# Experts' last block multiplied into the sum on chip, with a shorter router, in a two-layer hybrid inference step on one core

### Which function is being tuned?

```python
y_p = y_p + gt_p * o_p
...
moe = (moe_w_grp[i], moe_b_grp[i], moe_w_exp[i], moe_b_exp[i], moe_w1[i], moe_w3[i], moe_w2[i])
y_p = y_p + gt2_p * hier_moe(modulate(y_p, norm_ffn[i], sh2_p, sc2_p), *moe)

def hier_moe(x, w_grp, b_grp, w_exp, b_exp, w1, w3, w2):
    pg = softmax(xt @ w_grp + b_grp)                     # 4 groups
    p_sel, g_sel = top_k(pg, 1)
    le = (xt @ w_exp + b_exp).reshape(-1, 4, 4)          # 4 experts in each
    le_g = le[chosen group]
    vals, idx = top_k(softmax(le_g), 2)
    wts = p_sel * vals / sum(vals)
    gate = one_hot(g_sel * 4 + idx) weighted by wts
    hid = silu(xt @ w1[e]) * (xt @ w3[e])                # D_EXPERT = 256
    y = sum over e of (hid * gate[e]) @ w2[e]
```

### What does the change do?

The rows of the last block (block 15, step 13) don't go to HBM any more. At the start of the experts VectorE cuts each token's weight for that block out of `weight` and builds a 64 x 384 matrix `by_row` that holds it at the row's place (it uses `where` and `in_pos`, kept from the router). After the last step TensorE multiplies the block's result by `by_row` into all eight banks of PSUM, as the start of the transposed sum. The other rows are fetched from `y_rows` by SyncE as soon as the put of step 12 has landed; VectorE weighs them, and TensorE adds them into the same banks by matmuls with the identity (before these were transposes). The sum stage is part of the experts' stage. SyncE's last three prefetches come behind the fetch. Since rows of `y_rows` are now read that nobody wrote, ScalarE's queue fills it with zeros in the projection stage.

The router computes partial logits with the weights stationary (padded to 32 columns, four column groups), copies them, and folds them by a 0/1 matrix. VectorE's chain works on group and expert logits together, and the overflow offsets and weights are computed after the list. In ada VectorE adds the squares first, and TensorE needs 3 matmuls for the mean, after the fifth piece. Nine small loads go from SyncE's queue to ScalarE's, ahead of the tokens. The chunks of the norm's last step are split anew (POOL has none in the joined stage).

The diff, cut to its core:

```diff
 phase_inputs:
-            for n, at, m in rvecs:
+            for n, at, m in rvecs[0:5]:
                 sp.dma_start(rows[0][at:at + m, :], flat(a[n])).then_inc(vec_in, 16)
...
+            for n, at, m in rvecs[5:]:
+                act.dma_start(rows[0][at:at + m, :], flat(a[n])).then_inc(vec_in, 16)
...
             load_tokens(k, act, xt, x_in)
 Norm:
-    ACT_PART, POOL_PART, DVE_PART = (0, 1, 3, 4, 6), (2, 5), (7,)
+    ACT_PART, POOL_PART, DVE_PART = (0, 2, 4, 6), (1, 3, 5), (7,)
 phase_ada:
-                if c == 2:
-                    for o in range(DC):
-                        pe.wait_ge(norm.squared, o // 2 + 1)
-                        norm.mean_of(o, squares[:, o, :])
                 if c == 4:
+                    norm.mean_of_total(pe, 3)
+                if c == 5:
                     norm.broadcast(pe)
...
+            for i, m in enumerate((4, 2)):
+                dve.wait_ge(norm.squared, 4) if i == 0 else dve.wait_ge(norm.added, 1)
+                nc.vector.tensor_tensor(squares[:, 0:m, :], squares[:, 0:m, :], squares[:, m:2 * m, :], ALU.add).then_inc(norm.added, 1)
+            dve.wait_ge(norm.added, 2)
+            nc.vector.tensor_tensor(norm.total, squares[:, 0, :], squares[:, 1, :], ALU.add).then_inc(norm.added, 1)
 phase_rwkv_project:
+            act.dma_start(k.a["y_rows"].rearrange("(p a) (b n) -> p (a b) n", p=P, n=512),
+                          zeros.unsqueeze(1).to_broadcast([P, 4 * T // P, 512])).then_inc(zero_out, 16)
 phase_router:
+            pe.wait_ge(padded, 1)
+            for half in range(2):
+                for g in range(4):
+                    last = nc.tensor.matmul(k.psum[32 * g:32 * g + 32, 0, 0:T], w[:, 4 * half + g, :], h[:, 4 * half + g, :],
+                                            start=half == 0, stop=half == 1)
+            last.then_inc(part_done, 1)
+            turn_rows(0)
+            pe.wait_ge(part_ok, 1)
             for n in range(NT):
-                for c in range(DC):
-                    last = nc.tensor.matmul(k.psum[:, n, 0:20], h[:, c, P * n:P * n + P], w[:, c, :], start=c == 0, stop=c == DC - 1)
+                last = nc.tensor.matmul(k.psum[:, 1, 20 * n:20 * n + 20], partial[:, P * n:P * n + P], fold, start=True, stop=True)
...
 phase_moe, TensorE:
+            for c in range(DC):
+                if c in (0, 4):
+                    pe.wait_ge((y_half0, y_half1)[c // 4], PAIRS)
+                nc.tensor.matmul(k.psum[:, c, 0:T], ys[LAST % 2][0:BT, P * c:P * c + P], by_row, start=True, stop=False)
+            for n in range(NT):
+                pe.wait_ge(summed, n + 1)
+                for c in range(DC):
+                    last = nc.tensor.matmul(k.psum[:, c, P * n:P * n + P], got[1][:, n, P * c:P * c + P], k.ident[:],
+                                            start=False, stop=n == NT - 1)
 SyncE:
-            prefetch(k, sp, first, first + len(ringed))
+            prefetch(k, sp, first, first + len(ringed) - 3)
+            for parity, puts in ((0, (LAST + 1) // 2), (1, LAST // 2)):
+                sp.wait_ge(y_out[parity], 16 * puts)
+            for n in range(NT):
+                for i in range(2):
+                    sp.dma_start(got[i][:, n, :], a["y_rows"][T * i + P * n:T * i + P * n + P, :]).then_inc(fetched[n], 16)
+            for n in range(first + len(ringed) - 3, first + len(ringed)):
+                load_piece(k, sp, n + NS, first)
 ScalarE, VectorE at the end of the stage:
+                norm.shift_act(act, (0, 2, 4, 5))
...
+                norm.shift_on(dve, nc.vector, (1, 3, 6, 7))
```

More of the change, by code:

```diff
@@ L102, in constants @@
     out["c_sel"] = sel
+    fold = np.zeros((P, NG + NE))
+    for g in range(4):
+        fold[32 * g + np.arange(NG + NE), np.arange(NG + NE)] = 1.0
+    out["c_fold"] = fold
     out["c_order"] = np.tile(np.arange(EPG, 0, -1.0), (P, NT)).reshape(P, NT * EPG)
@@ L1778, in _, with first_of @@
-            nc.vector.tensor_tensor(both.rearrange("p (n e) -> p n e", n=NT), pick[:, 0], pick[:, 1], ALU.add).then_inc(chosen, 1)
+            def first_of(dst, less):
+                then(nc.vector.scalar_tensor_tensor(mark, less, 0.0, order[:, 0:1, :].to_broadcast([P, NT * G5, EPG]), ALU.is_ge, ALU.mult))
+                then(nc.vector.tensor_reduce(top, mark, AX.X, ALU.max))
+                then(nc.vector.tensor_tensor(dst, mark, wide(top), ALU.is_equal))
+            dve.wait_ge(part_done, 1)
@@ new lines, in _ @@
+            nc.vector.tensor_copy(partial, k.psum[:, 0, 0:T]).then_inc(part_ok, 1)
+            dve.wait_ge(logit_done, 1)
+            nc.vector.tensor_tensor(lg, k.psum[:, 1, 0:NT * 20].rearrange("p (n j) -> p n j", n=NT),
+                                    bias.unsqueeze(1).to_broadcast([P, NT, 20]), ALU.add).then_inc(logit_ok, 1)
+            dve.wait_ge(logit_ok, 1)
+            then(nc.vector.tensor_reduce(m1, five, AX.X, ALU.max))
+            nc.vector.tensor_tensor(d1, five, wide(m1), ALU.subtract).then_inc(group, 1)
@@ new lines, in _ @@
+            dve.wait_ge(group, 1)
+            first_of(one1, d1)
+            then(nc.vector.scalar_tensor_tensor(d3, one1, -BIG, d1, ALU.mult, ALU.add))
+            then(nc.vector.tensor_reduce(m2, d3, AX.X, ALU.max))
+            then(nc.vector.tensor_tensor(d2, d3, wide(m2), ALU.subtract))
+            first_of(one2, d2)
+            then(nc.vector.tensor_tensor(both4, one1, one2, ALU.add))
+            chosen_group = one_g.unsqueeze(3).to_broadcast([P, NT, NG, EPG])
+            nc.vector.tensor_tensor(both.rearrange("p (n g j) -> p n g j", n=NT, g=NG),
+                                    both4.rearrange("p (n g) j -> p n g j", n=NT)[:, :, 1:G5, :], chosen_group, ALU.mult).then_inc(chosen, 1)
@@ new lines, in _ @@
+            for i, src in enumerate((pos, blk)):
+                then(nc.vector.tensor_tensor(prod[:, i], pick.rearrange("p k n e -> p k (n e)"),
+                                             src.rearrange("p n e -> p (n e)").unsqueeze(1).to_broadcast([P, 2, NT * NE]), ALU.mult))
+            nc.vector.tensor_reduce(where.rearrange("p s m -> p (s m)"), prod.rearrange("p s k (n e) -> p (s k n) e", e=NE),
+                                    AX.X, ALU.add).then_inc(rank_ok, 1)
+            dve.wait_ge(rank_ok, 1)
@@ L1789, in _ @@
             then(nc.vector.tensor_reduce(found, flags, AX.X, ALU.add))
-            then(nc.vector.tensor_scalar(unused, count[:, 0:OVER], over_sum[:, NE - 1:NE], float(NOWHERE), ALU.is_ge, ALU.mult))
+            then(nc.vector.tensor_reduce(total_over, over[:, 1:1 + NE], AX.X, ALU.add))
+            dve.wait_ge(listed, 1)
+            rows_at = k.psum[:, 2, 0:PAIRS]
+            then(nc.vector.tensor_scalar(missing, rows_at, 0.5, float(NOWHERE), ALU.is_lt, ALU.mult))
+            then(nc.vector.tensor_scalar(second, rows_at, T + 0.5, -float(T), ALU.is_ge, ALU.mult))
```

315 lines of the change are left out of this document (148 added, 167 removed).

### What did one profiled run look like?

One profiled execution on the slowest core, in us unless ns is written; L12 is line 12 of the kernel. 1 busy time (PEld: TensorE's weight loads), 2 busy tenths in 40 slices (PEclk: granted clock), 3 DMA queues, 4 the chain that ended last, 5 costly groups with the idle time before them and its releaser, 6 DMA issues. The chain is left out here.

```text
span 1587.4 us, 21701 instructions
## 1 busy us (share of the span) xinstructions
PE 1325.0 (83%) x8603; PEld 931.1 (59%) x8603; DVE 516.3 (33%) x1152; ACT 336.1 (21%) x834; POOL 355.7 (22%) x689
## 2 busy tenths in 40 slices
PE   6699986999999988799577898479987884998865
PEld 4356842788788877635444565255675554555534
DVE  1710064465565555362410111130025433111115
ACT  1200161233232221031311111021115312111111
POOL 0000003345444432100023232000007400233300
PEclk8799975899999989689689999779998995999995
DMA  9532043557655424206269977638220152877713
GB/s 328 171 105 80 0 126 116 169 164 224 184 172 162 137 49 137 106 5 243 93 244 394 355 273 245 236 72 171 92 71 1 54 242 88 322 268 248 267 68 119
DMA packets 199764, 262.01 MB, mean 165 GB/s; under 512 B 94128, under 2 KB 155968, under 8 KB 184048
## 3 DMA queue, kind: packets, MB, share of 16 engines
q1 hardware_dynamic: 166048, 222.51, 41.7%
q0 software_dynamic: 17312, 31.51, 5.4%
q10 hardware_dynamic: 16304, 6.61, 2.3%
HBM read 300.27 MB, written 26.34 MB: 206 GB/s over the span
## 5 line engine op out<-in xcount | busy, mean ns | idle before, releaser
L1911 PE MATMUL psum<-ring,slab 128*64 128x256 f32 x896 | 197.0, 402 | 32.6 <-DMA slab<-moe_w,slab 30.3
L1911 PE MATMUL psum<-slab 128*64 128x256 f32 x832 | 179.0, 392 | 0.0
L1911 PEld LDWEIGHTS psum<-ring,slab 128*64 128x64 f32 x896 | 118.7, 146 | 94.9 <-issue 54.4
L1911 PEld LDWEIGHTS psum<-slab 128*64 128x64 f32 x832 | 110.1, 141 | 3.6 <-issue 1.0
L1939 PE MATMUL psum<-ring,ws 128*64 128x512 f32 x224 | 94.1, 595 | 16.9 <-issue 15.3
L2032 DVE TENSOR_TENSOR ws<-ws,psum 128x256 f32<-128x256 f32 (+1 forms) x28 | 17.2, 614 | 241.1 <-PE psum L1911 241.1
L2155 PE MATMUL psum<-slab,ring 128*128 128x384 f32 x256 | 84.8, 495 | 6.0 <-PEq L166 6.0
L1939 PE MATMUL psum<-slab,ws 128*64 128x512 f32 x208 | 87.5, 598 | 1.3 <-issue 1.3
L1972 POOL DMA_INDIRECT y_rows<-slab x28 | 28.3, 1009 | 252.8 <-DVE slab L2042 252.8
L613 PE MATMUL psum<-slab,ring 128*128 128x384 f32 x256 | 82.7, 486 | 0.0
L1237 DVE TENSOR_TENSOR ws<-psum,causal 128x512 f32<-128x512 f32 x96 | 62.9, 685 | 48.6 <-PE psum L933 46.7
(11 more groups left out here) (344 smaller groups left out, 2440.6 us busy)
## 6 DMA issues: line engine op xcount, KB each, us to landing
ring<-moe_w SPq DMA_DIRECT2D x84, 1024.0 KB, 6.9
ring<-ada_w SPq DMA_DIRECT2D x48, 1024.0 KB, 9.2
ws<-inverses SPq DMA_DIRECT2D x48, 256.0 KB, 3.7
slab<-moe_w SPq DMA_DIRECT2D x12, 1024.0 KB, 8.7
ring<-na_w_qkv SPq DMA_DIRECT2D x12, 1024.0 KB, 5.3
slab<-y_rows SPq DMA_DIRECT2D x12, 512.0 KB, 3.8
ring<-rwkv_w_r SPq DMA_DIRECT2D x4, 1024.0 KB, 7.9
ring<-rwkv_w_k SPq DMA_DIRECT2D x4, 1024.0 KB, 5.2
```

The lines of the kernel that those rows point to most:

```text
L1911: last = nc.tensor.matmul(k.psum[BT * g:BT * g + BT, h_bank(s, kind), 0:DE], cols_[s % 2][:, c, BT * g:BT * g + BT], w[g][:, c, :], start= ...
```

### What were the times without the change?

| | |
|---|---|
| median of 3 runs | 1603.58 us |
| the 3 runs | 1603.58, 1609.02, 1592.74 us |
| profiled execution | 1589.24 us |
| its span in the trace | 1587.4 us |
| mean granted TensorE clock | 0.885 |
| PE / PEld busy | 83% / 59% |
| DVE / ACT / POOL busy | 33% / 21% / 22% |

### What happened to the run time?

Change in run time: -2.8%.

| | before | changed |
|---|---|---|
| median | 1598.16 us (4 runs) | 1541.55 us (4 runs) |
| range | 1590.73 to 1609.02 | 1531.4 to 1545.91 |
| profiled execution | 1589.24 us | 1539.84 us |
| span in the trace | 1587.4 us | 1538.0 us |
| mean granted TensorE clock | 0.885 | 0.913 |

The ratio of changed to before is 0.9716, 95% interval 0.9672 to 0.976: faster. It is taken over fast runs alone (a kernel also has executions some per cent longer, at a lower clock), so it is not the quotient of the two medians, which is 0.965, and the runs listed here are too few to work it out again. It stands for some 45 us. The forecast of 1547 us was 5.5 us above the median. In the two traces the span fell by 49.4 us, against a predicted sum of 53.5.

What follows compares the result with a forecast made beforehand. TensorE, busy 83%, bounds the kernel except in chains of small steps: front, routers, experts' end with sum. Savings of 18.0 + 14.1 + 13.7 + 6.6 + 1.1 = 53.5 us give 1535.7; 11 us carried over makes 1547, range 1526 to 1566.

Steps and rivals of the forecast that it cites:

- Routers: Both router stages: faster logits, selection and placement, less a longer tail, save 9.0 us each, 18.0 in all.
- the rival of unhidden weight loads: Routers: 16 weight loads not overlapped with matmuls add 3.5 us to each router, 7 us in all, 1554; chance 0.05.
- Join: Experts joined to the sum: residual starts 9.8 us behind the last expert matmul; 14.1 us less in layer 0, 13.7 in layer 1.
- rival "fetch late": Joined stage: the put lands 6 to 8.4 us behind and VectorE follows the DMA; 3 to 5 us per layer, 1555; chance 0.14.
- The rival of a slow clock behind the join: Stage behind the join: TensorE is handed on at 1.2 GHz and stays there, about 1640 us; chance 0.02.
- the 0 for the three late weight loads: End of the experts: the last three weight loads, now behind the fetch, are wanted over 12 us later and cost nothing.
- Front: Input and ada stages: 6.8 us less in ada, 1.8 less in the shift, 2 lost on inputs; 6.6 less in all.
- the rival "tokens late": Input stage: weight pieces take most of the DMA engines, stage grows by 6 us; price 4 to 5 us, 1552; chance 0.15.
- Zeros to y_rows: Projection stage: 3.1 MB of zeros share the DMA engines with weight pieces; taken as 0, with 3 us kept for the range.
- the experts' extra start work: Start of the experts: 9 vector instructions and 3 transposes lie beside the first gather; costed at nothing, 2.8 us a layer if uncovered.
- Shift in the two output stages: Two projection-out stages: ScalarE does 8 instead of 10 steps, saving 0.5 us each, 1.1 in all.
- the 11 us carried from the profiled execution to the median: Whole kernel: the profiled execution ran below the runs' median; 11 us of this added to 1535.7 gives 1547.

Runs made afterwards that it cites:

- weights wait: Changed kernel, with SyncE's five further weight pieces held until the tokens have landed: ratio 0.9583 to the kernel before, and 0.9571 when measured again.
- product twice: Changed kernel, with the eight products of the last block's rows done twice, the first overwritten: 1552.88 us, ratio 0.9756 to the kernel before.
- inputs undone, again: Changed kernel with the input stage of the kernel before, measured a second time: 1524.15 us, ratio 0.9588 to the kernel before.

### Why was the prediction right, and where not?

- **Routers: right.** 17.7 us in the traces and 17.8 in time for 18.0. Step by step: logits 5.22 us after the start (said 5.2), choices to ranks 4.62 (4.5), placement 4.34 (4.3), the tail 1.55 longer (1.4). The logits product took 2.79 us, at the lower clock level, for the 2.7 worked out from the ada row, so the rival of unhidden weight loads is out: 16 loads at 0.217 us would have made it 6.3.
- **Join: right in mechanism, 3.6 us too small in the two traces.** They give 31.4 us for 27.8; against the mean of nine joined traces it is 29. Residual at 9.38 us behind the last expert matmul (9.8). TensorE is the bound, shown by the doubled product; rival "fetch late" did not hold, since put end to fetch was 3.66 and 1.63 us, but in layer 0 it was 1.9 us away. The 48 transposes took 5.62 us, 0.117 each, for the assumed 0.13. The mean passes took 6.72 instead of 7.96 us, which had been counted as no gain; over the nine joined traces they took 6.6 to 8.7 us, 7.7 in the mean, so hardly any of that is the join's to keep. The shift cost 1.0 us for 1.4. The rival of a slow clock behind the join did not hold either: 995.4 to 1006.3 ran at a granted clock of 1.00, and the QKV stage took 130.5 to 132.8 us in the joined traces, 131.1 to 132.2 in the others. That also bears out the 0 for the three late weight loads, which that stage takes.
- **Front: wrong, the rival "tokens late" held, and at more than its price.** The failing step is "between 1 us gained and 6 lost; nearest is an equal share, 2 us lost": 9.03 were lost, also more than the rival's 6, and the front came out 7.65 us above its term where the rival had 4 to 5. The ada stage itself (13.98 us for 13.4) and its shift were right. With equal shares of about 0.2 MB per us each, 1.5 MB would have been in 7.5 us behind the issue. What happened can be read from a few rows. The vectors are in at 10.91, the tokens behind them in the same queue at 21.82: 10.9 us for 1.5 MB, 0.14 MB per us, a third of what the engines moved:

```profile
DMA packets 2720, 8.73 MB, mean 291 GB/s; under 512 B 528, under 2 KB 1440, under 8 KB 1952
```

```profile
4.00:22.00 18.00, 1.24 (x4) 0.72 (x5) 0.61 (x2) 1.60 (x3) 0.00 (x0) 1.00 1.00 400
```

```profile
q1 hardware_dynamic: 301, 2.20, 66.0%
q10 hardware_dynamic: 300, 1.16, 36.2%
```

  (The first is the DMA view of 0 to 30 us, the second a window, the last two are the DMA view of 12 to 20 us: queue, packets, MB, share of the engines' time; q1 is SyncE's queue and q10 ScalarE's.) The 768 packets of 8 KB or more are six pieces of 128 partitions; a token row of 1024 floats is 4 KB. While both queues have work they move the same number of packets, 301 and 300, and so 2.20 against 1.16 MB: turn by turn, 4 KB against 8 KB is a third. The Trainium skill ("DMA: Bandwidth & Descriptors", Queues, rings and completion order) says that an engine serves its queues by packets in turn; the measured third agrees, and the prediction had named the rule and then shared by bytes. The vectors ahead of them were late too: in at 8.68 us with one piece in the way ("weights wait"), at 10.91 with six. So of the 8.9 us by which the tokens came later than there, 2.2 are the vectors' and 6.7 the tokens' own. That the vectors lost theirs by the same turns is likely and not shown. That the masks at the end of the queue would hold the barrier was not seen at all.
- **Zeros to y_rows and the experts' extra start work: 0 was said.** The start work ends before the gathered rows arrive, by its rows; the zeros, like the late weight loads, were not tried by themselves. The projection stages (projections and rates), where the zeros are written, took 199.9 us before and changed.
- **Shift in the two output stages: not shown.** 1.1 us was said and 1.4 read, but the first of the two stages took 101.8 to 104.3 us in the other traces, so a microsecond there is within the spread.
- **The time: close in part by luck.** The sum of the terms missed by 4.1 us (in the main the front, 7.65 us worse than said, and the join, 3.6 better), and the 11 us carried from the profiled execution to the median were 1.7 in the changed kernel. The first error makes the forecast 4.1 us too low, the second 9.3 too high, and 5.5 above the median is what is left (rounded). The stated range, 1526 to 1566, is also some 4 us lower than its own terms give (1589.24 less 62 plus 3, and less 40 plus 20: 1530 to 1569); the median lies in both.

### What carries over to other kernels?

When a load is moved to another queue, ask what else will be in flight when it lands, and share by packets: a load of small rows beside pieces of large rows got the smaller part here, and everything behind it in its queue waited too, down to the last constant that a barrier needs. A round trip through memory and a barrier at the end of a dense stage (put and fetch; taking them away won 15 to 16 us a layer here, net) can be bought off with a few microseconds of matmuls on rows that are still on chip. It pays most when the fetch of the rest goes out before TensorE is through: sent 0.8 us behind, it cost 5.7 to 5.8 us of the gain. Before a stage of unchanged code is explained, look at it in several traces: here it moved by 21 us by itself.

### What did the runs show of the hardware?

- A 384-column fp32 product with 32 columns of weights in four column groups ran 16 records in 2.79 us with all 128 rows in use, loads included, at a granted clock of 0.50 (changed kernel, first router).
- Two DMA queues with 8 KB and 4 KB packets shared 421 GB/s about two to one: 301 packets and 2.20 MB against 300 and 1.16 (changed kernel, 12 to 20 us).
- The granted clock of one stretch of equal code was between 0.88 and 0.94 from one execution to the next, 5% of its time (scan, "product twice" and "inputs undone, again").
